# A decoder block in float32: the branch and output projections by seven products of quarters in place of eight

### Which function is being tuned?

```python
y_diff = o_diff.reshape(b, s, DIFF_WIDTH).astype(x.dtype) @ w_br_diff[l]
...
y_sb = o_sb.reshape(b, s, SB_WIDTH).astype(x.dtype) @ w_br_sb[l]

gates = jax.nn.sigmoid((h @ w_gate[l]).astype(f32)).reshape(b, s, N_BRANCHES, d)
mixed = (gates[:, :, 0] * y_diff.astype(f32) + gates[:, :, 1] * y_sb.astype(f32)).astype(x.dtype)
x = x + mixed @ w_out[l]

hn = rms_norm(x, g_moe[l]).reshape(t_tok, d)
...
acc = jnp.zeros((t_tok, d), f32)
for e in range(N_EXPERTS):
    y_e = (jax.nn.silu(hn @ w_up_gate[l, e]) * (hn @ w_up[l, e])) @ w_down[l, e]
    acc = acc + combine[:, e:e + 1] * y_e.astype(f32)
x = x + acc.reshape(b, s, d).astype(x.dtype)
return rms_norm(x, g_final)
```

### What was edited?

`w_br` and `w_out` are computed in units of 256 tokens by 1024 columns, each by seven products of quarters (128 tokens, half of the sum, 512 columns), p1 to p7, in place of eight: four units for `w_br` (sb, diff, sb, diff) of two slots each, two for `w_out` of four slots each. A slot now holds a chunk of both halves of the sum by 1024 columns. For each chunk VectorE forms four sums or differences of weight quarters (`mix` t1 to t4, 128x1024 each), and for each set of tokens four sums of token quarters. Each product gathers in a bank of its own; VectorE combines the seven banks (with a copy of p1 by ScalarE) into the four output quarters. The products that need only the first half of the sum come first (p1, p7); in the last unit those of one column block come last (p4, p2). The gates are multiplied in by GpSimd for the first three `w_br` units and by VectorE for the fourth. Of the first expert slots, two are asked for during `w_out` and two after p3 of the last chunk. The diff is cut; left out are semaphores, the turning helpers, GpSimd's copies of rows and the old lines that stand in the kernel above.

```diff
@@ -136,6 +136,12 @@
         prob = part(small_mem, 2048, 2, 3 * P)
         diff, z, soft, stick, aT_diff, aT_sb = (part(small_mem, 2816 + n * 3 * P, 3 * P) for n in range(6))
 
+        sum_of = [[part(qkv_flat, (8 + 2 * w) * KH * P + n * KH // 2 * P, KH // 2, P) for n in range(4)] for w in (0, 1)]
+        out_s1, out_s2, out_s4 = (part(qkv_flat, (8 + n) * KH * P, KH, P) for n in range(3))
+        out_s3 = part(qkv_flat, 7 * KH * P, KH, P)
+        out_w1, out_w2 = (part(qkv_flat, (5 + n) * KH * P, 2, BLK) for n in range(2))
+        branch = [part(small_mem, n * 2 * PAIR * BLK, TT, PAIR, BLK) for n in range(2)]
+        sums_d = part(small_mem, BLK, 3, BLK)
         s1, s2, s3, s4 = (part(small_mem, (1 + n) * KH * P, KH, P) for n in range(4))
 
         act_sb = part(small_mem, 0, 2, BLK)
...
@@ -319,9 +331,9 @@
 
         w_in_d = w_in[0].rearrange("(h c k p) (i n) -> c h i p k n", h=2, c=CHUNKS, p=P, n=2 * BLK)
         w_gate_d = w_gate[0].rearrange("(h q k p) (b n) -> h q b p k n", h=2, q=2, p=P, n=BLK)
-        w_out_d = w_out[0].rearrange("(h q k p) (b n) -> h q b p k n", h=2, q=2, p=P, n=BLK)
-        w_br_d = [w[0].rearrange("(q k p) (b n) -> q b p k n", q=2, p=P, n=BLK)
-                  for w in (w_br_diff, w_br_sb)]
+        w_out_d = w_out[0].rearrange("(h c k p) (i n) -> i c h p k n", h=2, c=CHUNKS, p=P, n=2 * BLK)
+        w_br_d = [w[0].rearrange("(h c k p) (i n) -> i c h p k n", h=2, c=2, p=P, n=2 * BLK)
+                  for w in (w_br_sb, w_br_diff)]
         up_d = [w[0].rearrange("(g e) (p j k) n -> j e g p (k n)", e=SIDE, p=P, k=RUN)
                 for w in (w_up_gate, w_up)]
         down_d = w_down[0].rearrange("(g e) (p f u) n -> f e g p (u n)", e=SIDE, p=P, u=2)
@@ -334,6 +346,48 @@
 
         def quarter(s, h, j):
             return slots[s].rearrange("p (h k j n) -> p h j k n", h=2, k=2, j=2)[:, h, j]
+
+        UNITS = 6
+        LAST = UNITS - 1
+        chunks_of = [2, 2, 2, 2, CHUNKS, CHUNKS]
+        late = ("p2", "p4", "p5", "p6", "p3")
+        orders = [[("p1", 0), ("p1", 1), ("p7", 0), ("p7", 1)] + [(p, c) for c in range(2) for p in late]
+                  for _ in range(4)]
+        orders.append([("p1", 0), ("p1", 1), ("p1", 2), ("p7", 0), ("p7", 1), ("p7", 2), ("p1", 3), ("p7", 3)]
+                      + [(p, c) for c in range(CHUNKS) for p in late])
+        orders.append([(p, c) for c in range(CHUNKS) for p in ("p1", "p7", "p6", "p5", "p3")]
+                      + [(p, c) for c in range(CHUNKS) for p in ("p4", "p2")])
+        mixes = [(u, "t3", c) for u, c in ((0, 0), (0, 1))]
+        for u in range(LAST):
+            for c in range(chunks_of[u]):
+                mixes += [(u, "t2", c), (u, "t4", c), (u, "t1", c)]
+            if u < LAST - 1:
+                mixes += [(u + 1, "t3", c) for c in range(chunks_of[u + 1])]
+        for c in range(CHUNKS):
+            mixes += [(LAST, t, c) for t in ("t3", "t2", "t1", "t4")]
+        mix_count = {m: n + 1 for n, m in enumerate(mixes)}
+        chunk_start = [sum(chunks_of[:u]) for u in range(UNITS)]
+        frees = {(u, ("p3", "p2")[u == LAST], c) for u in range(UNITS) for c in range(chunks_of[u])}
+        done_when = {}
+        for u in range(UNITS):
+            for p, c in orders[u]:
+                if (u, p, c) in frees:
+                    done_when[u, p, c] = (slots_used, RING * (TURN_BR + 1) + chunk_start[u] + c + 1)
+                else:
+                    done_when[u, p, c] = (out_product, sum(s is out_product for s, _ in done_when.values()) + 1)
+
+        in_turn = ("p6", "p2", "p7", "p3", "p4", "p5")
+        read_count = {(u, p): len(in_turn) * u + n + 1 for u in range(4) for n, p in enumerate(in_turn)}
+        read_count.update({(LAST - 1, p): len(in_turn) * 4 + n + 1
+                           for n, p in enumerate(("p2", "p4", "p5", "p6", "p7", "p3"))})
+        turn_at = [(3, "p7", 0), (3, "p7", 1), (3, "p2", 0), (3, "p4", 0)]
+        mix_banks = (5, 2, 0, 6)
+        turn_x2_at = [("p3", 0), ("p7", 1), ("p3", 1), ("p7", 2)]
+        x2_banks = ((3, 3), (3, 3), (2, 6), (0, 1))
+
+        def place(u, c):
+
+            return (chunk_start[u] + c) % RING, TURN_BR + (chunk_start[u] + c) // RING
 
         qkv_cols = qkv[:, :, :, :, :].rearrange("p t a (c h) d -> p t (a c) (h d)", c=2)
         gate_cols = gates[:, :, :].rearrange("p t (b n) -> p t b n", n=BLK)
@@ -386,15 +440,18 @@
                     load(s, i + TURN_GATE, [w_gate_d[s % 2, q].rearrange("(i j) p k n -> i j p k n", j=PAIR)[i, s // 2]
                                             for q in range(2)])
             for n in range(2 * OUT_BLOCKS):
-                load(n % RING, TURN_BR + n // RING, [w_br_d[1 - n % 2][q, n // 2] for q in range(2)])
-            sp.wait_ge(sb_out, 1 + HEADS)
-            fill_expert(RING + 1, 1, 0)
+                u, c = n // 2, n % 2
+                load(n % RING, TURN_BR + n // RING, [w_br_d[u % 2][u // 2, c, h] for h in range(2)])
             for n in range(2 * OUT_BLOCKS):
                 if n == RING:
                     sp.wait_ge(mix_turned, 2 * OUT_BLOCKS)
-                load(n % RING, TURN_OUT + n // RING, [w_out_d[n % 2, q, n // 2] for q in range(2)])
-                if n >= RING and n != RING + 1:
-                    fill_expert(n, n - RING, 0)
+                    fill_expert(RING + 2, 2, 0)
+                    fill_expert(RING + 3, 3, 0)
+                load(n % RING, TURN_OUT + n // RING, [w_out_d[n // CHUNKS, n % CHUNKS, h] for h in range(2)])
+            sp.wait_ge(*done_when[LAST, "p3", CHUNKS - 1])
+            sp.wait_ge(out_mixed, len(mixes))
+            fill_expert(RING, 0, 0)
+            fill_expert(RING + 1, 1, 0)
 
             with sp.Fori(0, GROUPS - 1) as g:
                 load_experts(g, g, range(MORE, LOADS))
...
@@ -509,12 +566,22 @@
+            pool.wait_ge(gates_open, 1)
+            for u in range(3):
+                own = gates[:, :, (OUT_BLOCKS, 0)[u % 2] * BLK + u // 2 * 2 * BLK:][:, :, 0:2 * BLK]
+                other = gates[:, :, OUT_BLOCKS * BLK + u // 2 * 2 * BLK:][:, :, 0:2 * BLK]
+                pool.wait_ge(branch_made, u + 1)
+                pool.tensor_tensor(own, own, branch[u % 2].rearrange("p t j n -> p t (j n)"), ALU.mult)
+                pool.drain().then_inc(gated, 1)
+                if u == 1:
+                    pool.tensor_tensor(own, own, other, ALU.add)
+                    pool.drain().then_inc(mixed, 1)
+
...
@@ -713,65 +770,99 @@
...
+            product_bank = {"p1": 4, "p2": 5, "p3": 6, "p5": 0, "p7": 1, "p6": 2, "p4": 3}
+
+            def product(u, p, c):
+
+                s, turn = place(u, c)
+                chunks = chunks_of[u]
+                half = 2 * chunks
+                if u < LAST - 1:
+                    tokens = (sbT, diffT)[u % 2]
+                    a11, a12, a22 = tokens[:, 0:half, 0], tokens[:, half:, 0], tokens[:, half:, 1]
+                    sum1, sum2, sum3, sum4 = sum_of[u % 2]
+                else:
+                    a11, a12, a22 = mixT[:, 0:half, 0:P], mixT[:, half:, 0:P], mixT[:, half:, P:T]
+                    sum1, sum2, sum3, sum4 = out_s1, out_s2, out_s3, out_s4
+                a, b, mix = {"p1": (a11, quarter(s, 0, 0), None), "p2": (a12, quarter(s, 1, 0), None),
+                             "p3": (sum4, quarter(s, 1, 1), None), "p4": (a22, quarter(s, 0, 1), "t4"),
+                             "p5": (sum1, out_w1, "t1"), "p6": (sum2, out_w2, "t2"),
+                             "p7": (sum3, quarter(s, 0, 1), "t3")}[p]
+                pe.wait_ge(slot_full[s][0], 16 * (turn + 1))
+                pe.wait_ge(slot_full[s][1], 16 * (turn + 1))
+                if mix:
+                    pe.wait_ge(out_mixed, mix_count[u, mix, c])
+                for k in range(2):
+                    mm = pe.matmul(bank[4 if (u, p) == (LAST, "p2") else product_bank[p]][:], a[:, 2 * c + k], b[:, k],
+                                   start=(c == 0 and k == 0), stop=(c == chunks - 1 and k == 1))
+                mm.then_inc(done_when[u, p, c][0], 1)
+
+            pe.wait_ge(proj_act, 2 + IN_BLOCKS + GATE_BLOCKS)
+            pe.wait_ge(proj_dve, 2 + IN_BLOCKS + GATE_BLOCKS)
+            for u in range(UNITS):
+                for p, c in orders[u]:
+                    if c == 0 and u:
+                        if p == "p1":
+                            pe.wait_ge(out_copied, u)
+                        elif (u, p) == (LAST, "p2"):
+                            pe.wait_ge(out_copied, LAST + 1)
+                        else:
+                            pe.wait_ge(bank_read, read_count[u - 1, p])
+                    if c == 0 and p == "p1" and u == 1:
+                        pe.wait_ge(diffT_act, 1 + HEADS)
+                    if c == 0 and p == "p1" and u == LAST - 1:
                         pe.wait_ge(mixT_made, OUT_BLOCKS)
+                    if c == 0 and p == "p7":
+                        pe.wait_ge(sums_made, (1, 3, 3, 3, 4, 5)[u])
```

(270 more changed lines are left out.)

78 lines of the change are left out of this document (17 added, 61 removed).

### What did one profiled run look like?

One profiled execution on the slowest core, in us unless ns is written; L12 is line 12 of the kernel. 1 busy time (PEld: TensorE's weight loads), 2 busy tenths in 40 slices (PEclk: granted clock), 3 DMA queues, 4 the chain that ended last, 5 costly groups with the idle time before them and its releaser, 6 DMA issues.

```text
span 1756.4 us, 15824 instructions
## 1 busy us (share of the span) xinstructions
PE 1346.2 (77%) x5946; PEld 591.0 (34%) x5946; DVE 370.3 (21%) x747; ACT 201.1 (11%) x421; POOL 51.2 (3%) x108
## 2 busy tenths in 40 slices
PE   8999999999999999997457466474574665745845
PEld 4444444445544444444113123131131231311311
DVE  3455444333333111003002020020020100200203
ACT  1000000232232200001002010010020100100101
POOL 0012000000000000001000000000000000000000
PEclk9999999999999999998779777787797787876978
DMA  7455445334423354643999999999999999999996
GB/s 299 163 171 192 165 169 191 117 123 143 141 98 143 144 193 143 246 184 127 428 429 428 428 427 429 429 428 427 429 429 428 428 428 429 428 428 428 429 428 266
DMA packets 79053, 526.28 MB, mean 300 GB/s; under 512 B 5536, under 2 KB 5872, under 8 KB 54064
## 3 DMA queue, kind: packets, MB, share of 16 engines
q1 hardware_dynamic: 78016, 524.31, 73.6%
q0 software_dynamic: 416, 1.38, 0.3%
q10 hardware_dynamic: 592, 0.21, 0.0%
HBM read 523.77 MB, written 2.10 MB: 299 GB/s over the span
## 4 chain that ended last, share of the span: by engine, by line
PE 58%; DMA 37%; SPq 2%; issue 1%; DVE 1%; DVEq 0%; ACT 0%; ACTq 0%
DMA ring<-in_w_up_gate 24%; PE bank L632 14%; DMA ring<-in_w_down 13%; PE bank L589 13%; PE bank L847 8%; PE bank L758 6%; PE bank L740 6%; PE bank L865 4%; PE bank L622 3%; SPq L372 1%; PE bank L820 1%; DMA x_tok<-in_x 0%; PE bank L811 0%; PE bank L668 0%; PE bank L711 0%
## 5 line engine op out<-in xcount | busy, mean ns | idle before, releaser
L589 PE MATMUL bank<-ring,hT 128*128 128x512 f32 x512 | 226.7, 596 | 2.3 <-DVEq L1203 2.3
L847 PE MATMUL bank<-ring,hT 128*32 128x512 f32 x1024 | 138.9, 704 | 108.1 <-DMA ring<-in_w_up_gate 108.1
L847 PE MATMUL bank<-qkv,hT 128*32 128x512 f32 x512 | 131.5, 672 | 92.5 <-DMA gates<-in_w_up 86.1
L589 PEld LDWEIGHTS bank<-ring,hT 128*128 128x128 f32 x512 | 96.0, 191 | 111.1 <-issue 110.7
L847 PE MATMUL bank<-gates,hT 128*32 128x512 f32 x512 | 131.5, 673 | 0.0
L865 PE MATMUL bank<-qkv,small_mem 128*32 128x512 f32 x256 | 73.4, 739 | 67.0 <-DMA gates<-in_w_down 67.0
L865 PE MATMUL bank<-ring,small_mem 128*32 128x512 f32 x448 | 64.4, 739 | 72.4 <-DMA ring<-in_w_down 72.4
L758 PE MATMUL bank<-ring,hT 128*128 128x512 f32 x256 | 111.3, 593 | 0.7 <-ACT hT L989 0.7
L740 PE MATMUL bank<-ring,qkv 128*128 128x512 f32 x256 | 110.4, 592 | 0.0
L847 PEld LDWEIGHTS bank<-ring,hT 128*32 128x32 f32 x1024 | 40.4, 127 | 200.9 <-issue 200.8
L847 PEld LDWEIGHTS bank<-qkv,hT 128*32 128x32 f32 x512 | 36.5, 122 | 173.9 <-issue 173.2
(11 more groups left out here) (243 smaller groups left out, 1126.2 us busy)
## 6 DMA issues: line engine op xcount, KB each, us to landing
ring<-in_w_up_gate SPq DMA_DIRECT2D x64, 2048.0 KB, 20.8
qkv<-in_w_up SPq DMA_DIRECT2D x32, 2048.0 KB, 15.2
gates<-in_w_up SPq DMA_DIRECT2D x32, 2048.0 KB, 23.6
ring<-in_w_down SPq DMA_DIRECT2D x30, 2048.0 KB, 20.4
ring<-in_w_in SPq DMA_DIRECT2D x48, 1024.0 KB, 7.2
ring<-in_w_gate SPq DMA_DIRECT2D x32, 1024.0 KB, 6.6
qkv<-in_w_down SPq DMA_DIRECT2D x16, 2048.0 KB, 17.0
gates<-in_w_down SPq DMA_DIRECT2D x16, 2048.0 KB, 25.7
```

The source lines that it names most:

```text
L589: mm = pe.matmul(bank[2 * j + t][:], hT[:, KH * half + k, t * P:(t + 1) * P], slot(s)[:, k], start=(step == 0 and k == 4 * q), stop=(step ...
L847: mm = pe.matmul(bank[w][c, :], xgT[:, k, c], weights[j][:, kk], start=(k == 0), stop=(k == KD - 1), tile_position=(0, j * SLOTS))
```

### How fast was the old version?

| what | value |
|---|---|
| time, median of 3 runs | 1757.96 us (1756.45 to 1758.52) |
| the profiled execution: time, span | 1758.17 us, 1756.4 us |
| mean granted TensorE clock, share of full speed | 0.888 |
| PE busy | 1346.2 us (77%) |
| DVE busy | 370.3 us (21%) |
| ACT busy | 201.1 us (11%) |
| POOL busy | 51.2 us (3%) |
| HBM traffic over the span | 299 GB/s |

### What was expected?

TensorE was taken to bound w_br and w_out, the expert stream what follows. 27.5 us of matmuls saved, less 8.7 at seams, plus 1.7 given back, net 20.5 us: 1738 us, range 1732 to 1747.

### What happened to the run time?

The edit hardly moved the run time (+0.36%).

The changed kernel takes 1763.74 us (median of 8 runs, 1762.80 to 1764.57) against 1757.90 us before. The ratio is 1.0036, with a 95% interval of 1.0025 to 1.0047: slower by 5.8 us, where 20 us less had been forecast.

A forecast was written before the change was run, and what follows sets the result against it.

The forecast's parts named there:

- 27.5 us saved in matmuls: w_br and w_out: 512 matmul records of 0.429 us become 448, 27.5 us less if the pace stays.
- 8.7 us lost at the seams: VectorE stalls TensorE between units: 5.4 us at unit 1, 2.4 first w_out unit, 0.6 start, 0.3 other seams.
- 1.7 us given back: One addition instead of two at the end, and the 1.1 us wait for mixT, give back about 1.7 us.
- the expert stream passing the net gain on: Behind w_out the expert loads bound, DMA 0.99 busy; the whole gain reaches the end, less perhaps 1 us.
- no bound on average: Per w_br unit, VectorE's added mixes and bank additions take 14.6 us beside 24.0 us; it stalls TensorE only at seams.
- The gap before unit 1: In w_br, VectorE has about 10.5 us of work after p6 of unit 0, TensorE 5.1 before p7: 5.4 lost.
- That of the first `w_out` unit: VectorE's additions, two mixes and four gating operations take 12.6 us against 10.3: 2.4 us lost.
- The start of `w_br`: A loss of about 0.6 us at the start, counted among the seams.
- a rest of 0.3 us: Seams other than unit 1, the first w_out unit and the start lose 0.3 us.
- The clock stays at 1.00: The w_br and w_out matmuls were counted at 0.429 us each, granted clock 1.00, if the pace stays.
- Way to the other side: GpSimd's gate products slow VectorE's mixes: 29 us per w_br unit against 24, 21 lost, about 1759; within 0.2% 0.05, slower 0.04.
- six expert loads of 2 MB: Loads of 4.9 us each, 29.4 us, begin 7 us before w_out ends, done at +22.5, ahead of the slot release.

### Why was the prediction wrong: the size of the loss at the seams?

The prediction was 1738 us, with 27.5 us saved in matmuls, 8.7 us lost at the seams (the passages from one unit of `w_br` or `w_out` to the next), 1.7 us given back, and the expert stream passing the net gain on. Measured: 1763.74 us, against 1757.90 before.

**The main cause.** While GpSimd multiplies gates (three products and one sum of 128x2048, 4.5 to 5.3 us each), a VectorE operation that reads two tensors in SBUF, the on-chip memory, does not finish until GpSimd's has: a token sum of 0.69 us took 4.98, weight mixes of 1.2 us took 5.58, 5.34 and 5.59. These fall right at the seams, where TensorE has little work ahead, so TensorE waits. With these four GpSimd operations moved to VectorE, nothing else changed, the kernel took 1746.65 us, 17.1 us less than the changed kernel, and TensorE's idle time in `w_br` and `w_out` fell from 23.0 to 7.8 us. That is 17.1 of the 25.7 us between the forecast and the measured time.

**Step by step.**

- *Matmuls: 512 records become 448, 27.5 us less.* Right. TensorE's busy time in the stage fell by 20.1 us; about 4.3 us were given back in matmuls at the lower clock, and 1.7 us are routing matmuls that now lie ahead of the last `w_out` product; some 1.4 us are left unassigned.
- *VectorE does 14.6 us of work beside 24.0 us of products, so it is no bound on average; only seams cost.* Right as an average: with everything at its own length VectorE fits, gate products included.
- *The seams cost 8.7 us.* This is the step that failed. They cost 23.0 us of gaps. The gap before unit 1 was forecast at 5.4 us and came out at 9.5; with GpSimd's products taken away it is 5.2. That of the first `w_out` unit was forecast at 2.4 and is 2.0. The start of `w_br`, put down with 0.6 us, shows no gap. But units 2 and 3, put down with a rest of 0.3 us, had gaps of 8.25 and 2.83 us, and both go when GpSimd's products are taken away. The sum took the durations of VectorE's operations from a stage in which GpSimd did next to nothing beside them.
- *The clock stays at 1.00.* Missed, and not priced. Behind the gaps of 9.5 and 8.3 us about 8.6 us of matmuls ran at a granted clock of 0.50, which costs 4.3 us.
- *Way to the other side: VectorE slowed to about double by GpSimd, 21 us lost, 1759 us.* This came closest. The direction and the engine were right, the mechanism was another: the operations are held until GpSimd's ends, not stretched evenly, and only those that run beside it; that gaps and clock cost 18.6 us more than forecast (23.0 - 8.7 + 4.3), near the 21 us, is luck. All outcomes that are not faster were given 0.09 together, although the change itself puts 128x2048 products on GpSimd at the very moment when VectorE makes the next unit's operands.
- *The expert stream passes the gain on.* Right for the stream, and here it passed on a loss. With the gate products on VectorE, the token sums of unit 1 made in unit 0, and the load of `g_final` asked for last, the first expert matmul came 23.0 us earlier after the start of `w_br` than before the change, and the kernel took 24 us less. But the routing part between `w_out` and the experts was taken as it was, and it grew by 2.7 us. The forecast had six expert loads of 2 MB begin 7 us before `w_out` ends. Two of them were asked for 16 us before its end, at 789.9 us, and the other four, for the ring slots, between 793.5 and 806.5 us, where before the change they went out one by one between 759.6 and 804.3 us. So the DMA engines are full while routing runs; GpSimd's load of `g_final`, which took 4.8 us to land, then took 12.1, and GpSimd's next drain ended with the landing. With that load asked for last, the way from the last `w_out` matmul to the first expert matmul was 4.0 us shorter and the kernel took 1758.63 us. That the part grew by 2.7 us only is in part due to 16 routing matmuls (1.7 us) that used to stand in it and now lie ahead of it.

The account from the first `w_br` matmul to the first expert matmul, which grew by 5.0 us: 27.5 us fewer matmuls and 0.7 us of old idle time gone; 23.0 us of gaps, 4.3 us of lower clock, 1.7 us of routing matmuls moved into the stage, 2.7 us of growth of the routing part. That adds to 3.5 us; about 1.5 us are not assigned.

On the port: the Trainium skill, page "SBUF — State Buffer", section "Who interferes with whom", says that a VectorE instruction with two SBUF inputs contends with a GpSimd instruction that reads SBUF, and that the one that is issued first keeps the shared ports for its whole instruction while the other is blocked. By that rule each of the long VectorE operations should last as long as the rest of GpSimd's product and its own length: for the mix that starts with a product that is an estimate of 4.50 + 1.2 = 5.7 us, where 5.58 was measured. The trace agrees, and also on the order: where a VectorE sum (603.63) began just before GpSimd's product (603.69), the sum kept its 0.69 us and the product took 4.98 us in place of 4.50. The same page says that an instruction with one SBUF input does not contend, which VectorE's bank additions would be; none of them ran beside a GpSimd product in these traces, so no run here shows it.

On the clock: the Trainium skill, page "TensorE: Matmul & The Clock Gate", Part 1, describes a gate that halves TensorE's clock by how busy TensorE has been. The trace agrees as far as it goes: in `w_br` and `w_out` 0.50 shows only in gaps of TensorE or behind them, with 1.00 through these stages before the change.

### What carries over to other kernels?

Before work is given to GpSimd because VectorE is the busier engine, look at what VectorE does in the same microseconds. Here an operation of VectorE with two SBUF inputs waited for GpSimd's whole instruction, so that a "free" GpSimd product of 4.5 us cost VectorE 4.4 us, more than the 2.4 us that VectorE needs for the product itself. Here it paid to leave the work on VectorE, in a stretch where that had slack; leaving it on GpSimd but moving it to such a stretch was not tried. When a fill of weights is moved later, look for small loads and drains on the critical path that will then queue behind it.

### What did the runs show of the hardware that was not expected?

- A GpSimd drain that follows a load asked for by GpSimd ended only when that load had landed. In the changed kernel the load landed at 811.02 + 12.1 = 823.1 us and the next operation began at 823.28; with the gate products on VectorE at 795.34 + 12.0 = 807.3 and 807.54; with the token sums of unit 1 made in unit 0 at 806.11 + 12.2 = 818.3 and 818.53. With the load behind the drain there was no wait. The operation ahead of the drain (815.72) was not held.
- That load of 1 MB took 4.6 us with no other expert load under way (asked for last, at 820.93 us), 4.8 us in the kernel before, with the rest of one 2 MB load still ahead of it, and 12.0 to 12.2 us beside the full expert stream.
- The time that matmuls run at the lower clock behind a gap of TensorE does not follow from the gap's length alone. Behind gaps of 9.51 and 8.25 us it was 3.5 and 5.1 us in the changed kernel, and 4.7 and 5.7 us behind the same gaps with the load of `g_final` asked for last. Behind a gap of 3.9 us it was 5.2 us, and behind a gap of 2.8 us 3.4 us in one kernel and none in two others. So a gap that is cut may give back less than its length.
- Beside short GpSimd operations VectorE was slowed, and not held for long: while GpSimd copied four blocks in the changed kernel (from 756.31 us on, 1.76 us each in the mean, 1.05 us where nothing stood beside them), four weight mixes took 1.90 to 2.12 us in place of 1.2.
